# Picking tokens with the one-hot operand stationary, and moving four window copies, in a hybrid decoder step

### What does this kernel compute?

```python
def _hier_moe(h, ...):
    lg = hf @ w_rg + b_rg                      # 4 groups, top 1
    le = ... hf @ w_re[grp] + b_re             # 8 experts of the group, top 2
    wt = p_grp[:, None] * softmax(v2)
    eid = grp[:, None] * 8 + i2
    order = argsort(eid.reshape(-1))           # rows listed expert by expert
...
    def expert_block(args):
        xblk, e = args
        return (silu(xblk @ w_eg[e]) * (xblk @ w_eu[e])) @ w_ed[e]
...
for g, d in enumerate((1, 4, 16)):             # windows of 128 * d rows, 8 sample sequences
    buf = dil_states[g][l]                     # (8, window, 2, 4, 64) float32
    kv_all = concatenate([buf, new_rows], axis=1)
    ds_l[g].append(kv_all[:, 1:])
```

### What does the change do?

Three things are changed. The picking of the first expert's tokens swaps its operands: the one-hot matrix is the stationary operand and 512 columns of the token rows move, so the result has tokens as rows; ScalarE copies it to SBUF, four transposes turn it, and a second copy writes `xT[0]`. Three 1 MB copies of the middle window go from the end of SyncE's program into the list that it issues around its first expert loads. The second 4 MB copy of the largest window goes from SyncE's end to GpSimd, which issues it on its own queue once the gate/up product of the last expert is done.

```diff
@@ -216,7 +216,7 @@
 
         s_gu, s_sg, s_act, s_aTp, s_aT, s_yt, s_yrow, = (sem(n) for n in "s_gu s_sg s_act s_aTp s_aT s_yt s_yrow".split())
 
-        s_first, s_idx, s_pairs, s_pick, s_comb, s_spread, s_grow, s_alpha, s_q, s_yq, s_yout, = (sem(n) for n in "s_first s_idx s_pairs s_pick s_comb s_spread s_grow s_alpha s_q s_yq s_yout".split())
+        s_stp, s_loaded, s_first, s_firstr, s_idx, s_pairs, s_pick, s_comb, s_spread, s_grow, s_alpha, s_q, s_yq, s_yout, = (sem(n) for n in "s_stp s_loaded s_first s_firstr s_idx s_pairs s_pick s_comb s_spread s_grow s_alpha s_q s_yq s_yout".split())
 
         s_y, s_out, s_st, s_stb, s_vout, = (sem(n) for n in "s_y s_out s_st s_stb s_vout".split())
 
@@ -822,11 +822,16 @@
             pe.wait_ge(s_h2, 6)
             pe.wait_ge(s_first, 1)
             bk = take("first", 4)
-            for k in range(KC):
-                for t, (t0, tn) in enumerate(TT):
-                    i = mm(bk[:, k * SLOT:(k + 1) * SLOT], h2[0:tn, t, k * P:(k + 1) * P], first_pick[t][0:tn, :],
+            for t, (t0, tn) in enumerate(TT):
+                for half in range(2):
+                    i = mm(bk[half * SLOT:(half + 1) * SLOT, :], first_pick[t][0:tn, :], h2[0:tn, t, half * 512:(half + 1) * 512],
                            start=(t == 0), stop=(t == 2))
             done("first", i)
+            pe.wait_ge(s_firstr, 1)
+            bk = take("firstT", 6)
+            for j in range(4):
+                i = tr(bk[:, j * P:(j + 1) * P], tokw[:, j * P:(j + 1) * P], ident)
+            done("firstT", i)
 
             def spread_tokens():
 
@@ -1255,8 +1260,11 @@
             act.wait_ge(s_rlg, 2)
             A(work[:, 420:423], work[:, 420:423], ACT.Exp).then_inc(s_rexp, 1)
             bk = filled(act, "first")
-            i = copy(xT[0], bk[:, :].rearrange("p (k s) -> p k s", k=KC))
-            freed("first", i, s_xT)
+            i = copy(tokw[:, 0:512], bk[:, :])
+            freed("first", i, s_firstr)
+            bk = filled(act, "firstT")
+            i = copy(xT[0].rearrange("p (h j) s -> p h j s", h=2), bk[:, :].rearrange("p (j h s) -> p h j s", j=4, h=2))
+            freed("firstT", i, s_xT)
             act.wait_ge(s_xsd, 6 * 16)
             for t, (r0, rn) in enumerate(XT):
                 act.dma_start(xrow[t][0:rn, :], xs_d[r0:r0 + rn, :]).then_inc(s_xrow[(0, 1, 1, 2, 2)[t]], 16)
@@ -1312,7 +1320,7 @@
             for t, (t0, tn) in enumerate(TT[0:2]):
                 act.wait_ge(s_y, t + 1)
                 act.dma_start(y_prompt[0, t0:t0 + tn, :], x[0:tn, t, :]).then_inc(s_out, 16)
-            act.wait_ge(s_st, 16 * (3 * NB - EARLY + 3))
+            act.wait_ge(s_st, 16 * (3 * NB - EARLY + 2))
             act.wait_ge(s_stb, 16 * 8 * EARLY)
             act.wait_ge(s_vout, 16 * 10)
             act.wait_ge(s_kout[0], 16 * 8)
@@ -1995,6 +2003,16 @@
                         out=xs_d[:, :], out_offset=bass.IndirectOffsetOnAxis(ap=didx[0:tn, 3 * i_ + t:3 * i_ + t + 1], axis=0),
                         in_=h2[0:tn, t, :], in_offset=None, bounds_check=NA - 1, oob_is_err=False,
                     ).then_inc(s_xsd, 16)
+            pool.wait_ge(s_round, 1)
+            n_r = pool.value_load(rounds_i[0:1, 0:1], min_val=1, max_val=MAXR)
+            pool.wait_ge(s_gu, pool.snap(n_r * NE))
+            pool.sem_inc(s_loaded, 1)
+            pool.wait_ge(s_loaded, 1)
+            n = (P * DIL[2] - 1) // 16 * 16 * 512
+            src = st16[0, NB - 2].rearrange("w a h d -> (w a h d)")
+            dst = d16s[0, NB - 2].rearrange("w a h d -> (w a h d)")
+            pool.dma_start(dst[0:n].rearrange("(a m) -> a m", a=16), src[512:512 + n].rearrange("(a m) -> a m", a=16),
+                           max_dma_last_dim=LATE_RUN).then_inc(s_stp, 16)
             pool.wait_ge(s_yq, 1)
             for g in range(4):
                 pool.dma_start(y_sample[:, 0, g * 256:(g + 1) * 256], xq[32 * g:32 * g + NB, :]).then_inc(s_yout, 16)
@@ -2068,7 +2086,7 @@
                 sp.dma_start(st_out[g][0, :, n:w - 1].rearrange("b w a h d -> b (w a h d)"),
                              states[g][0, :, n + 1:w].rearrange("b w a h d -> b (w a h d)")).then_inc(s_st, 16)
 
-            late = [(2, b) for b in range(EARLY, NB - 2)] + [(1, b) for b in range(3, NB)] + [(0, b) for b in range(NB)]
+            late = [(2, b) for b in range(EARLY, NB - 2)] + [(1, b) for b in range(NB)] + [(0, b) for b in range(NB)]
             for at, slot in enumerate((4, 5, 0, 1, 2, 3)):
                 if at % 2 == 0:
                     for g, b in (late[0:2], late[2:4], late[4:6])[at // 2]:
@@ -2090,9 +2108,9 @@
                     sp.wait_ge(s_yt, 2 * m2 + s + 1)
                     load_expert(s, 2, e + s)
 
-            for g, b in ((2, NB - 1), (2, NB - 2), (1, 0), (1, 1), (1, 2)):
-                copy_state(g, b, LATE_RUN)
+            copy_state(2, NB - 1, LATE_RUN)
             sp.wait_ge(s_out, 2 * 16)
+            sp.wait_ge(s_stp, 16)
             sp.wait_ge(s_yout, 4 * 16)
 
 
```

### What does the profiler show before the change?

One profiled execution on the slowest core, in us unless ns is written; L12 is line 12 of the kernel. 1 busy time (PEld: TensorE's weight loads), 2 busy tenths in 40 slices (PEclk: granted clock), 3 DMA queues, 4 the chain that ended last, 5 costly groups with the idle time before them and its releaser, 6 DMA issues.

```text
span 1047.4 us, 13010 instructions
## 1 busy us (share of the span) xinstructions
PE 916.1 (87%) x5240; PEld 482.3 (46%) x5240; DVE 393.2 (38%) x626; ACT 179.7 (17%) x442; POOL 81.3 (8%) x83
## 2 busy tenths in 40 slices
PE   6499889898998887999579999999999999999991
PEld 4385667367884443574455333333333333333330
DVE  2028999786333332147642212211222112111214
ACT  2311223232213120010502111110111101110110
POOL 0202222120001223000020000000000000000000
PEclk9899999999998998599859999999999999999996
DMA  9996899787889999999976899999999999999999
GB/s 308 402 362 241 332 401 395 288 335 272 305 289 417 425 427 365 332 367 354 396 261 261 349 424 423 426 430 426 426 424 429 427 425 425 427 429 425 425 393 315
DMA packets 68793, 392.34 MB, mean 375 GB/s; under 512 B 4570, under 2 KB 11278, under 8 KB 47063
## 3 DMA queue, kind: packets, MB, share of 16 engines
q1 hardware_dynamic: 52160, 295.92, 71.6%
q0 software_dynamic: 9200, 81.86, 19.3%
q10 hardware_dynamic: 7392, 13.98, 3.8%
HBM read 386.03 MB, written 49.71 MB: 416 GB/s over the span
## 4 chain that ended last, share of the span: by engine, by line
PE 55%; DMA 30%; DVE 11%; issue 2%; ACT 1%; SPq 1%; ACTq 0%; DVEq 0%; POOLq 0%
DMA ring<-in_w_exp_up_dram 21%; PE bank L854 15%; PE bank L444 10%; DMA ring<-in_cache_v_pages_dram,pidx 5%; PE bank L872 4%; DVE ring L1385 3%; DVE S L1389 3%; PE bank L741 3%; PE bank L454 3%; DMA ring<-in_w_in_dram 2%; PE bank L881 2%; PE bank L647 2%; PE bank L717 2%; PE bank L827 1%; DMA ring<-in_cache_k_pages_dram,pidx 1%
## 5 line engine op out<-in xcount | busy, mean ns | idle before, releaser
L854 PE MATMUL bank<-ring,hT 128*64 128x512 f32 x1024 | 228.8, 598 | 12.3 <-DMA ring<-in_w_exp_up_dram 11.2
L854 PEld LDWEIGHTS bank<-ring,hT 128*64 128x64 f32 x1024 | 85.7, 138 | 152.2 <-issue 152.2
L444 PE MATMUL bank<-hT,ring 128*128 128x264 f32 x576 | 138.9, 398 | 7.4 <-DMA ring<-in_w_in_dram 7.4
L872 PE MATMUL bank<-ring,hT 128*64 128x512 f32 x512 | 116.9, 597 | 19.5 <-DVE hT L1794 19.5
L444 PEld LDWEIGHTS bank<-hT,ring 128*128 128x128 f32 x576 | 110.5, 196 | 28.6 <-issue 8.3
L1791 DVE TENSOR_TENSOR hT<-hT,bank 128x256 f32<-128x256 f32 x32 | 19.5, 610 | 219.8 <-ACT hT L1297 202.8
L1385 DVE TENSOR_TENSOR ring<-ring,qbc 128x4096 f32<-128x4096 f32 x16 | 70.7, 4417 | 44.4 <-ACTq L955 42.4
L947 ACT ACTIVATE work<-bank 128x512 f32<-128x512 f32 (+6 forms) x85 | 37.4, 450 | 261.6 <-PE bank L872 182.7
L872 PEld LDWEIGHTS bank<-ring,hT 128*64 128x64 f32 x512 | 40.4, 136 | 75.4 <-issue 75.4
L1389 DVE TENSOR_REDUCE S<-ring 128x64 f32<-128x4096 f32 x16 | 70.6, 4414 | 0.3
L881 PE MATMUL bank<-S,work 64*128 64x512 f32 x256 | 63.6, 615 | 1.5 <-ACT work L947 1.5
(11 more groups left out here) (362 smaller groups left out, 867.0 us busy)
## 6 DMA issues: line engine op xcount, KB each, us to landing
ring<-in_w_exp_up_dram SPq DMA_DIRECT2D x32, 2048.0 KB, 21.6
ring<-in_w_exp_down_dram SPq DMA_DIRECT2D x32, 2048.0 KB, 20.1
ring<-in_w_exp_gate_dram SPq DMA_DIRECT2D x32, 2048.0 KB, 17.1
ring<-in_w_ada_dram SPq DMA_DIRECT2D x12, 2048.0 KB, 14.4
out_dram<-in_state_dil_kv_dram SPq DMA_DIRECT2D x6, 4064.0 KB
ring<-in_w_in_dram SPq DMA_DIRECT2D x11, 2048.0 KB, 21.5
out_dram<-in_state_dil_kv_dram ACTq DMA_DIRECT2D x16, 508.0 KB
out_dram<-in_state_dil_kv_dram SPq DMA_DIRECT2D x8, 992.0 KB
```

The lines of the kernel that those rows point to most:

```text
L444: i = mm(bk[:, 0:NT], w[:, k, j * P:(j + 1) * P], hT3[:, k, :], start=(k == 0), stop=(k == KC - 1))
L854: i = mm(side(2, half).rearrange("p (m n) -> p m n", m=2), xT[s][:, k, :], w[:, :, k, half * 256:(half + 1) * 256], start=(k == 0), stop=( ...
L872: i = mm(side(4, half), aT[:, a:a + SLOT], w[:, f, half * 512:(half + 1) * 512], start=(f == 0), stop=(f == FC - 1))
```

### How long did it take before?

| | before |
|---|---|
| time, median of 3 runs | 1051.21 us (1049.95 to 1058.74) |
| profiled execution: time / span | 1049.23 us / 1047.4 us |
| TensorE matmul busy | 916.1 us, 87% of the span |
| VectorE / ScalarE / GpSimd busy | 393.2 / 179.7 / 81.3 us |
| DMA moved | 392.34 MB, mean 375 GB/s |
| chain that ended last | PE 55%, DMA 30% (up weights of the experts 21%), DVE 11% |
| chain by line | gate/up product L854 15%, down product L872 4%, picking L827 1% |

### What happened to the run time?

Change in run time: -0.54%.

| | before | after |
|---|---|---|
| time, median of 15 runs | 1051.02 us (1046.28 to 1058.74) | 1045.28 us (1042.32 to 1049.47) |
| ratio, with its 95% interval | 1 | 0.9946 [0.9929, 0.9963] |
| span of the profiled execution | 1047.4 us | 1043.4 us |
| DMA moved | 392.34 MB | 392.34 MB |

The kernel is 5.7 us faster, 0.54%. The forecast was 1043 us, 8 us faster.

The account below looks back on a forecast made before the run. The prediction took the kernel as bound by waits through the first expert's picking, then mostly weight loads, and by full transfers and the prompt rows' stores at the end. Shift 5 plus end 3 gave 8 us: 1043 us, range 1037 to 1050.

Parts of the forecast that it names:

- The picking takes about 5.3 us instead of 13.3: First expert's picking on TensorE: 12 wide instructions replace 48, about 5.3 us; first product starts near 538.5 instead of 544.2.
- wide matmuls might also bring the clock up 1 to 3 us sooner: TensorE around the first picking: wide matmuls may raise the clock sooner, worth 1 to 3 us more.
- That start shifts the whole weight stream by 5 us: From the first product on: the picking's saving moves all later weight loads earlier, taken as 5 us.
- copies that share the transfers with the scatter and ScalarE waiting: Around the first product: three copies, 3.1 MB, share partly idle transfer time with the scatter ScalarE awaits; Silu may wait.
- most of the rest of the span waits for weight loads: After the first product: most of the remaining span waits for expert weights, up weights alone 21% of the chain.
- The tail shrinks by 3 us: End of the kernel: prompt rows' stores, issued from 1034.67, set a floor; with less contention they end some 3 us sooner.
- The 9 us of transfer: End of the kernel: 3.1 MB less to move at 316 GB/s is 9 us of transfer.
- GpSimd's copy runs beside SyncE's and does no harm: End of the kernel: GpSimd's copy starts after the last product and should end before the prompt rows' stores.
- the worst case: GpSimd's late copy takes 53 us from about 1009, holding sample stores; kernel ends about 1064; slower by over 1%: 0.08.
- The sum, 8 us: Whole kernel: 5 us of weight-stream shift plus 3 us at the end make 8 us.

### Why was the prediction right in size by two errors that offset each other?

The main cause of the measured gain is the tail. The three 1 MB copies that no longer stand at the end let the last transfers and stores end 6.4 us sooner: from the second gate/up product to the end of the span the profile shows 469.0 us instead of 475.4. With the copies moved and the old picking kept, the ratio was 0.9935, all of the measured gain of the change (0.9946 [0.9929, 0.9963]).

Point by point:

1. *The picking takes about 5.3 us instead of 13.3, and the first product starts 5.7 us earlier.* Right: 5.58 us, and 538.56 instead of 544.20, so 5.6 us earlier. That wide matmuls might also bring the clock up 1 to 3 us sooner hardly showed here: the product took 8.83 us instead of 9.27. With the new picking alone the profiled execution had a mean granted clock of 0.67 over the picking, which took 4.50 us; then the product ended 17.2 us after the routing, 1.8 us sooner than with the change.

2. *That start shifts the whole weight stream by 5 us, somewhat less if Silu has to wait.* This is the step that failed. The second product did not start 5 us earlier but 2.4 us later (574.41 after 572.05; 2.1 us later counted from the routing's last cast, which lets the scatter start). The interval from the first product's end to the second's start grew from 18.6 to 27.0 us, 8.4 us, and that took all of the 6.3 us that the first product's end had gained since the routing. The prediction had named the mechanism, copies that share the transfers with the scatter and ScalarE waiting, and weighed it far too low; that the rows themselves would come late it did not name.

   The scatter's DMAs landed 10.8 us after issue instead of 5.4, and two waits hung on them. One is Silu's. ScalarE works in order and stood in its wait for the scatter, with the first expert's Silu behind it, until 547.67; then five reads and a load of its function table (1.28 us) came first, and Silu began 4.3 us after its product was done. TensorE stopped for 3.07 us, its granted clock went from 1.00 to 0.50 (1.2 GHz), and the next down product took 6.41 us instead of 3.65. Half of the 8.4 us lies ahead of Silu's start (4.2), half behind it: from there to the second product 22.8 us instead of 18.5, of which the slower down product is 2.8 and a wait for the rows 0.6. The other wait is that one. The reads were issued together with the next expert's weight loads and landed a median 16.0 us after issue instead of 6.2; TensorE was ready for their rows at 564.44 and went on at 565.08, and the last of them landed about 566.6, 0.3 us before it was used. So the path through Silu and the path through the rows met within 0.7 us, and the chain of waits runs through the rows. By these landings, as an estimate, a Silu on time alone would have brought the second product forward by only about 0.3 us.

   Four runs show that the copies beside the scatter are the cause. The new picking alone, without copies beside the scatter, gave 0.9953 and the second product 6.5 us earlier. With the three copies put behind a later weight load, away from the scatter, the ratio was 0.9876: both gains at once. With the copies left beside the scatter but the reads issued by SyncE it was 0.9887, though the scatter was as late: there ScalarE went to Silu directly, and the reads, ahead of SyncE's next weight loads, landed a median 6.0 us after issue. The moved copies with the old, slow picking lost nothing to the collision (18.6 us between the products): there ScalarE had issued the reads 6.4 us before the product ended, ahead of the weight loads. Each part alone is a gain; together they collide. How much each of the two waits would cost without the other no run shows, as none removes one alone.

   The prediction also held that most of the rest of the span waits for weight loads; the waits for the up weights, 21% of the chain, are about 220 us of the 475 from the second product on, under half.

   The Trainium skill, "DMA: Bandwidth & Descriptors", section "Queues, rings and completion order", says that a DMA engine goes round between the queues that have work for it, a packet at a time. The traces agree as far as they go: a scatter on GpSimd's queue took 10.8 us beside SyncE's copies and 4.5 with these copies moved away; in what shares the engines were split no run shows. The Trainium skill, "TensorE: Matmul & The Clock Gate", Part 1, "Architectural detail", says that ScalarE's queue is strictly first in, first out. This trace agrees, with Silu behind the reads 4.3 us after its product had ended.

3. *The tail shrinks by 3 us, since the prompt rows' stores set a floor close behind the copies.* The mechanism was right, the term was half of what was measured from the second product to the end: 6.4 us. The stores took 7.2 us from issue to landing while copies ran beside them, and 2.8 us without; 4.4 us of the gain are there. The other 2 us lay between that landing and the end of the span. Before, SyncE's copies ended last: from 1045 on, 0.17 MB still moved, and all on SyncE's queue (q1 in the list below). After, ScalarE's stores ended last, as forecast. The 9 us of transfer that the prediction set against this are 9.8 by its own 3.1 MB and 316 GB/s.

```profile
DMA packets 51, 0.17 MB, mean 42 GB/s; under 512 B 9, under 2 KB 9, under 8 KB 51
...
q1 hardware_dynamic: 51, 0.17, 10.2%
```

4. *GpSimd's copy runs beside SyncE's and does no harm; at worst it holds the kernel to 1064 us.* Right, it did no harm, but also no good: with the copy back on SyncE the tail was 469.1 us, and 469.0 with the change. It was issued at 1016.59, not near 1009 as the worst case had it, and landed 22.2 us later, at 1038.8, before the last store.

5. *The sum, 8 us.* Measured 5.7 by the medians, inside the range. The sum came near by luck, because the shift was too high by over 7 us (5 forecast, 2.4 the other way) and the tail too low by 3.4. By the two profiles alone the gain is 4.0 us; in the seven profiles the routing, in code that all the kernels share, ended anywhere from 528.2 to 538.0 us.

### What carries over to other kernels?

Before work is moved into an idle stretch of the transfers, ask which small transfer of that stretch an engine waits for, what else stands behind that wait in the engine's program, and what the data then meets on its way: here 3 MB beside a scatter undid a 6 us gain of TensorE, by a wait of ScalarE ahead of Silu and by reads that had slipped among the weight loads. Both had slack only as long as the step before was slow. The same bytes a little later kept both gains, and so did the wait and the reads on SyncE, ahead of its next loads, which came 3.4 us later there and cost nothing that shows (469.4 us from the second product to the end, beside 469.0). And when a stop is priced, look for a second wait on the same late transfer: here the rows came 0.6 us after TensorE was ready for them, so that a cure of the stop alone would have gained little by these landings.

### What was not expected of the hardware?

- At the lower clock few wide instructions beat many narrow ones clearly: 12 instructions of 512 columns took 5.58 us at a granted clock of 0.50 (0.46 us each), while 48 of 64 columns took 13.32 us (0.28 us each) at the same clock, though each of those moves an eighth of the columns. The weight loads of the 48, each of 128x128, filled 13.16 us of that.
- One stop of 3.07 us on TensorE, after a window at 1.00, was followed by a granted clock of 0.74 and then 0.50, and the work behind the stop took 4.2 us longer, of which 0.6 was a wait for rows.
- The transfers at the end, mostly copies from DRAM to DRAM, moved 310 to 345 GB/s from 1025 to 1040 us at a DMA share near 1.0, while weight loads in the loop moved 417 and 435 GB/s from 600 to 620 us at the same share. So a megabyte of copy at the end cost more time than a megabyte of weights.
